# Six layers on one core: where a mean square is taken, which engine takes the last root, and when a turn and eight sums run

## The chip, the cores and the metric

The kernel runs on one core of one Trainium2 chip. The metric is the device time of the program in microseconds (us). The kernel before takes 2828.41 us, the median of three runs (2828.08 to 2828.56).

A core has five instruction queues that run beside each other and meet only at semaphores: PE (TensorE: matmuls and transposes), DVE (VectorE), ACT (ScalarE), POOL (GpSimd) and SP (SyncE, here only a queue of DMAs). A wait stands in the queue: what is behind a waiting instruction on its engine waits too.

## The reference

The input x is 256 rows of 1024 values, all in float32. A first block of four layers is followed by a second block of two. What is computed, cut to the parts that the change touches:

```python
# first block, four layers; the mixer of layer 2 is nsa_attention
h = h + 0.5 * rms_norm(swiglu(rms_norm(h, g[0]), w_in, w_out), g[1])
m = rms_norm(h, g[2]);  m = mixer(m);  h = h + rms_norm(m, g[3])
h = h + 0.5 * rms_norm(swiglu(rms_norm(h, g[4]), w_in, w_out), g[5])

# within nsa_attention: queries, and three pairs of keys and values
q, kc, vc, ks, vs, kw, vw, g_logits = split(h @ w_in)
kcmp = compress(partial_rope(kc), cmp_pe[0], cmp_w1[0], cmp_w2[0])
vcmp = compress(vc, cmp_pe[1], cmp_w1[1], cmp_w2[1])
# compress: blocks of 32 tokens, every 16, plus pe, then silu(flat @ w1) @ w2

# second block, two layers
h = modulate(rmsnorm(x, norm1), sh1, sc1);   x = x + g1 * mixer_2(h)
h2 = modulate(rmsnorm(x, norm2), sh2, sc2);  x = x + g2 * ffn_2(h2)
return rmsnorm(x, final_norm)     # x * rsqrt(mean(x*x) + 1e-6) * weight
```

## The kernel before

**Stages.** There are 16 steps in a row: ffn, diff, ffn, ffn, moba, ffn, ffn, nsa, ffn, ffn, diff, ffn, and then mix2, ffn2, mix2, ffn2 for the second block. Between two steps stands a boundary, which adds the output of a step to the rows H and norms them for the next. The 256 rows are two tiles of 128 rows, t = 0 and t = 1, and a tile's 1024 columns are two halves, h = 0 and h = 1.

**Products.** Every product is taken in three parts: an operand is split into a high part (HI, XH, AH) and what is left of it (LO, XL, AL). Weights come by DMA into four buffers RAW; ACT copies a piece to HI (L1412, or L1419 with a gain), DVE subtracts to get LO (L1843, L1848), and PE multiplies (L698, L704, L788, L757). A piece ("split") has a number n; the function `split(upto)` of ACT and of DVE makes all pieces below `upto` that are not made yet. `st.w0` is the first piece of a step. Six HI and six LO buffers go round, so the HI of piece n waits until PE has used piece n-6.

**A boundary of the second block** is `modulated(b)` on ACT, DVE and POOL. There are four of them within the kernel (into mix2, ffn2, mix2, ffn2), and a last one, b.k == NK, that writes the result. For a tile, DVE adds the output of the step to H (L1934, or L1923 behind an ffn of the first block), half by half. ACT squares each half of H with a sum along the row (L1432, and an ACTIVATION_READ_ACCUMULATOR that writes the sum). DVE weights both halves, M = H * G (L1971), and adds the two sums and 1e-6 (L1974, the mean square v2). POOL takes the root r2 = v2 ** -0.5 (L2455). DVE multiplies M by the root and adds the shift (L1984; L1987 at the end of the kernel), and PE transposes the 128 x 128 pieces of M (L668), from which ACT and DVE make XH and XL (L1438, L1884). PE's first product of the next step needs these. Between the mean square and the use of the root, DVE makes the LO of one piece (L1843) for tile 0; before the squares of tile 0, ACT makes the HI of that piece.

**nsa.** The input product goes in blocks of 512 columns, in the order that NSA_BLOCKS gives. Block 0 is kc and vc, block 1 ks and vs, block 2 kw and vw, blocks 3 and 5 the queries, and block 4 the logits of the gates. POOL copies each head of kc, vc, ks and kw (q = 0 to 3) twice beside each other ("doubled", buffer DT, L2533), PE turns a doubled tile with eight transposes (`doubled(q, u)`, L668), and ACT takes them out of PSUM to XC for q = 0 (keys) and q = 1 (values), and to KSW for q = 2 and 3 (L1560, semaphore s_tn, two counts for each q). Both turns use the same two PSUM banks, so turn q waits until turn q-1 has been taken out (`turned_block`: `e.wait_ge(s_tn, st.c["tn"] + 2 * q)`). DVE adds the positions to XC in eight instructions that write E (L2239), four for the keys (kv = 0) and four for the values (kv = 1), and PE multiplies E with the weights of the compression (`windows`, L1043).

The order of PE, DVE, ACT and POOL is written out by hand in these functions; no scheduler moves anything.

Of the kernel before, what the change touches and what calls it, by code (L numbers as in the profile page):

```python
# [11 lines left out]
ALU = mybir.AluOpType  # L12
ACT = mybir.ActivationFunctionType
# [109 lines left out]
def build(nc, a, out, mods):  # L123
    ctx = ExitStack()
    with ctx:
# [20 lines left out]
        def sem(name):  # L146
            return ctx.enter_context(nc.semaphore(name))
# [164 lines left out]
        s_h = sem("s_h")  # L312
        s_u = sem("s_u")
        s_pv = sem("s_pv")
        s_pw = sem("s_pw")
        s_m = sem("s_m")
        s_rg = sem("s_rg")
# [270 lines left out]
        def stats_of(k, t):  # L588

            c = (k % 2) * 16 + 8 * t  # L590
            return [ST[:, c + j:c + j + 1] for j in range(8)]
# [67 lines left out]
        def _(e):  # L659
# [343 lines left out]
            def nsa(st):  # L1003
# [126 lines left out]
                first_block(st, 512)  # L1130
                later_block(st, 1, 512)
                doubled(0, 0)
                doubled(1, 1)
                later_block(st, 2, 512)
                doubled(2, 0)
                e.wait_ge(s_e, 8)
                windows(0)
# [257 lines left out]
        def _(e):  # L1395
# [89 lines left out]
            def modulated(b):  # L1485

                w = steps[b.k].w0 if b.k < NK else NS
                if b.add == "normed":
                    output_squares(b, 0)
                split(w + 3)  # L1490
                row_squares(b, 0)
                split(w + 4)
                if b.k == NK:
                    row_squares(b, 1)
                    return
                if b.add == "normed":
                    output_squares(b, 1)
                for h in range(2):
                    high(0, h, h, s_fl, b.at["fl"] + h + 1, s_xh)
                row_squares(b, 1)  # L1500
                split(w + 6)
# [327 lines left out]
        def _(e):  # L1829
# [106 lines left out]
            def modulated(b):  # L1936

                k, n = b.k, b.at
                w = steps[k].w0 if k < NK else NS
                if b.mod:  # L1940
                    e.wait_ge(s_g[b.g.buf], 16 * b.g.turn)
                    e.wait_ge(s_g[b.sc.buf], 16 * b.sc.turn)
                    e.scalar_tensor_tensor(out=G[b.g.buf][:, :], in0=G[b.sc.buf][:, :], scalar=1.0, in1=G[b.g.buf][:, :],
                                           op0=ALU.add, op1=ALU.mult).then_inc(s_rg, 1)
                for t in range(2):
                    n0, n1, v2, r2 = stats_of(k, t)[4:8]

                    def beside(h):

                        if t == 1 and k < NK:  # L1950
                            low(0, h, h, s_xh, n["fl"] + h + 1, s_xl)
                            split(w + 4)


                    if b.add == "normed":
                        by_gain(b, t)
                        beside(0)
                        added(b, t)
                        beside(1)
                    else:  # L1960
                        for h in range(2):
                            gated(b, t, h)
                            beside(h)
                    for h in range(2):
                        e.wait_ge(s_h, n["h"] + 2 * t + h + 1)
                        if t == 0 and h == 0:
                            if b.mod:
                                e.wait_ge(s_rg, n["rg"] + 1)
                            else:
                                e.wait_ge(s_g[b.g.buf], 16 * b.g.turn)  # L1970
                        e.tensor_tensor(part(M[:, t, :], h), part(H[:, t, :], h), part(G[b.g.buf], h), ALU.mult  # L1971
                                        ).then_inc(s_u, 1)
                    e.wait_ge(s_sq, b.h_sq[t])
                    e.tensor_scalar(v2, n0, n1, 1e-6, ALU.add, ALU.add).then_inc(s_pv, 1)  # L1974
                    if t == 0:
                        split(w + 3)
                    e.wait_ge(s_pw, b.h_pw[t])
                    if b.mod and t == 0:
                        e.wait_ge(s_g[b.sh.buf], 16 * b.sh.turn)
                    for h in range(2):  # L1980
                        e.wait_ge(s_u, n["u"] + 2 * t + h + 1)
                        m = part(M[:, t, :], h)
                        if b.mod:
                            e.scalar_tensor_tensor(out=m, in0=m, scalar=r2, in1=part(G[b.sh.buf], h),  # L1984
                                                   op0=ALU.mult, op1=ALU.add).then_inc(s_m, 1)
                        else:
                            e.tensor_scalar(m, m, r2, None, ALU.mult).then_inc(s_m, 1)  # L1987
                    if t == 1:
                        split(w + 5)
# [199 lines left out]
            def nsa(st):  # L2189
# [37 lines left out]
                rotated(1)  # L2227

                e.wait_ge(s_nw, 96)
                e.wait_ge(s_tn, c["tn"] + 4)  # L2230
                for kv in range(2):
                    for odd in range(2):
                        hs = slice(64 * odd, 64 * odd + 64)
                        for w in range(2):
# [191 lines left out]
        def _(e):  # L2426
# [141 lines left out]
            for st in steps:  # L2568
                if st.k > 0:
                    folded(bounds[st.k]) if st.fold else modulated(bounds[st.k])  # L2570
                {"ffn": ffn, "ffn2": ffn, "diff": diff, "moba": moba, "nsa": nsa, "mix2": mix2}[st.kind](st)
            modulated(bounds[NK])

            e.wait_ge(s_mods, 16 * sum(len(st.ada) for st in steps))

# [29 lines left out]
```

## Time and profile before

| What | Value |
|---|---|
| Time, median of 3 runs | 2828.41 us (2828.08 to 2828.56) |
| Profiled execution, its own time | 2828.45 us |
| Its span | 2826.6 us |
| PE busy | 2780.7 us, 98% |
| DVE busy | 1855.4 us, 66% |
| ACT busy | 1537.7 us, 54% |
| POOL busy | 185.5 us, 7% |
| DMA | 559.40 MB, mean 198 GB/s |
| Granted clock of PE | 0.999 of full speed |

The span is what the hardware profiler saw between the first and the last instruction; the time is 1.85 us longer. The profile page cuts the span in 40 slices, and PE is busy for nine tenths or more in all of them but the first and the last. A timeline lists, for each engine, when an instruction or a run of like ones began, how long it was busy, and in brackets how long the engine sat idle before it and who released it.

### The profile page before, as it was taken

The page shows a single profiled execution, that of the slowest core. Times are in us where ns is not written, and L with a number is a line of the kernel's source. Part 1 is how long each engine was busy: PE and PEld are TensorE (multiplying, and loading weights), DVE is VectorE, ACT ScalarE, POOL GpSimd, SP SyncE. Part 2 cuts the span into 40 slices and gives each one's busy share as a digit, 9 for nine tenths or more (in the row PEclk, how much of TensorE's full clock was granted, in tenths as well). Part 3 has the DMA queues.
Part 4 walks back from the last instruction along what each step waited for, and adds up shares of the span by engine and source line. Part 5 has one row for each costly group of instructions (what it writes and reads, how often), then busy time and mean ns, then how long its engine had stood idle before and what let it go on. Part 6 is the DMA issues. An engine that isn't in the chain of part 4 may idle for free.

```text
span 2826.6 us, 34708 instructions
## 1 busy us (share of the span) xinstructions
PE 2780.7 (98%) x13354; PEld 2268.8 (80%) x13354; DVE 1855.4 (66%) x2702; ACT 1537.7 (54%) x2658; POOL 185.5 (7%) x302
## 2 busy tenths in 40 slices
PE   8999999999999999999999999999999999999998
PEld 7887788888888888876888888788788788788786
DVE  6766776676567667666776776667754754746654
ACT  6547754654765465456654646665445444444443
POOL 1000100000000000015001001110100000000000
PEclk9999999999999999999999999999999999999999
DMA  8665466576546756661566675366655555655552
GB/s 261 232 213 185 142 218 245 188 235 210 185 141 211 252 186 229 218 204 47 189 222 228 216 260 190 118 211 224 239 204 189 202 190 191 209 192 170 195 186 90
DMA packets 358660, 559.40 MB, mean 198 GB/s; under 512 B 15680, under 2 KB 245056, under 8 KB 358240
## 3 DMA queue, kind: packets, MB, share of 16 engines
q1 hardware_dynamic: 350752, 535.02, 56.1%
q0 software_dynamic: 7600, 21.81, 2.3%
q8 instruction: 106, 1.74, 0.2%
q14 instruction: 58, 0.48, 0.1%
q10 hardware_dynamic: 144, 0.36, 0.0%
HBM read 556.03 MB, written 1.10 MB: 197 GB/s over the span
## 4 chain that ended last, share of the span: by engine, by line
PE 94%; DVE 3%; ACT 1%; issue 1%; POOL 0%; DMA 0%; SPq 0%; DVEq 0%; ACTq 0%; POOLq 0%
PE ps L698 39%; PE ps L788 27%; PE ps L704 20%; PE ps L668 4%; PE ps L869 1%; PE ps L900 1%; ACT SB L1576 1%; ACT JUNK L1432 0%; PE ps L757 0%; POOL ST L2455 0%; PE ps L910 0%; PE ps L877 0%; DVE XL L1884 0%; PE ps L845 0%; DMA RAW<-in_ffn_w_in 0%
## 5 line engine op out<-in xcount | busy, mean ns | idle before, releaser
L698 PE MATMUL ps<-HI,XH 128*128 128x512 f32 x2480 | 983.2, 396 | 3.0 <-DVE LO L1848 2.3
L698 PE MATMUL ps<-LO,XH 128*128 128x512 f32 x2480 | 968.0, 390 | 0.0
L1843 DVE TENSOR_TENSOR LO<-RAW,HI 128x1024 fp32r<-128x1024 f32 x468 | 569.0, 1224 | 341.6 <-ACT HI L1412 338.1
L704 PE MATMUL ps<-HI,XL 128*128 128x512 f32 x2480 | 767.5, 391 | 0.4
L1412 ACT ACTIVATE HI<-RAW 128x1024 fp32r<-128x1024 f32 x468 | 492.8, 1059 | 468.6 <-PE ps L788 314.1
L1848 DVE SCALAR_TENSOR_TENSOR LO<-RAW,GC,HI 128x512 fp32r<-128x512 f32 (+1 forms) x896 | 623.6, 746 | 188.8 <-ACT HI L1419 186.4
L1419 ACT ACTIVATE HI<-RAW,GC 128x512 fp32r<-128x512 f32 (+1 forms) x896 | 587.8, 714 | 153.7 <-PE ps L704 129.3
L704 PEld LDWEIGHTS ps<-HI,XL 128*128 128x128 f32 x2480 | 463.6, 188 | 107.9 <-DVE XL L1884 9.8
L698 PEld LDWEIGHTS ps<-HI,XH 128*128 128x128 f32 x2480 | 466.0, 188 | 100.5 <-DVE LO L1848 3.6
L698 PEld LDWEIGHTS ps<-LO,XH 128*128 128x128 f32 x2480 | 466.2, 188 | 92.0
L788 PE MATMUL ps<-HI,AH 128*128 128x512 f32 x856 | 266.3, 392 | 0.0
L788 PE MATMUL ps<-LO,AH 128*128 128x512 f32 x856 | 263.8, 389 | 0.0
L788 PE MATMUL ps<-HI,AL 128*128 128x512 f32 x856 | 263.7, 389 | 0.0
L788 PEld LDWEIGHTS ps<-HI,AH 128*128 128x128 f32 x856 | 158.8, 188 | 38.5 <-issue 6.9
L788 PEld LDWEIGHTS ps<-LO,AH 128*128 128x128 f32 x856 | 160.7, 188 | 33.7
L788 PEld LDWEIGHTS ps<-HI,AL 128*128 128x128 f32 x856 | 160.7, 188 | 33.6
L1519 ACT ACTIVATE AH<-ps 128x512 fp32r<-128x512 f32 x110 | 65.8, 598 | 190.3 <-PE ps L668 190.3
L2020 DVE TENSOR_TENSOR AL<-ps,AH 128x512 fp32r<-128x512 f32 x110 | 76.0, 691 | 107.0 <-ACT AH L1519 107.0
L1538 ACT ACTIVATE SG<-ps,ST 128x256 f32<-128x256 f32 x176 | 74.1, 472 | 132.6 <-PE ps L704 132.6
L2034 DVE SCALAR_TENSOR_TENSOR AF<-ps,ST,SG 128x256 f32<-128x256 f32 x176 | 77.1, 479 | 84.9 <-ACT SG L1538 84.9
L1878 DVE SCALAR_TENSOR_TENSOR ACC<-RAW,CS,ACC 128x512 f32<-128x512 f32 x168 | 126.2, 751 | 5.1
L2455 POOL TENSOR_TENSOR ST<-ST,NH 128x1 f32<-128x1 f32 x58 | 36.3, 625 | 916.7 <-DVE ST L1974 579.5
(217 smaller groups left out, 2058.4 us busy)
## 6 DMA issues: line engine op xcount, KB each, us to landing
RAW<-in_ffn_w_in SPq DMA_DIRECT2D x350, 512.0 KB, 4.6
RAW<-in_ffn_w_out SPq DMA_DIRECT2D x88, 1024.0 KB, 4.9
RAW<-in_w_ada SPq DMA_DIRECT2D x48, 1024.0 KB, 5.0
RAW<-in_w_in SPq DMA_DIRECT2D x44, 1024.0 KB, 5.0
RAW<-in_w_ffn_in SPq DMA_DIRECT2D x88, 512.0 KB, 4.6
RAW<-in_diff_w_in SPq DMA_DIRECT2D x24, 1024.0 KB, 5.0
RAW<-in_w_ffn_out SPq DMA_DIRECT2D x22, 1024.0 KB, 4.9
RAW<-in_moba_w_in SPq DMA_DIRECT2D x12, 1024.0 KB, 5.1
```

The lines of the kernel that those rows point to most:

```text
L668: i = e.transpose(dst[:, c * P:(c + 1) * P], v, ident)
L698: e.matmul(ps[:, b + t, 0:nw], XH[:, k, t * P:(t + 1) * P], q[s][:, c * nw:(c + 1) * nw], start=(k == 0 and q is HI), stop=False)
L704: i = e.matmul(ps[:, b + t, 0:nw], XL[:, k, t * P:(t + 1) * P], HI[s][:, c * nw:(c + 1) * nw], start=False, stop=(k == 7))
L788: i = e.matmul(ps[:, 4 + 2 * t + nh, :], x(k, t), q[s][:, nh * 512:nh * 512 + 512], start=(k == 0 and q is HI and x is th), stop=(k == chu ...
L1412: e.activation(HI[n % NSPLIT][:, 0:t.width], RAW[t.buf][:, h * t.width:(h + 1) * t.width], ACT.Copy).then_inc(s_hi, 1)
L1419: i = e.activation(HI[n % NSPLIT][:, c * w:(c + 1) * w], RAW[t.buf][:, h * t.width + c * w:h * t.width + (c + 1) * w], ACT.Copy, scale=g[c])
L1538: o = e.activation(SG[:, i, t], ps[:, b + t, 0:S], ACT.Silu, scale=r)
L1843: e.tensor_tensor(LO[n % NSPLIT][:, 0:w], RAW[t.buf][:, at[1] * w:(at[1] + 1) * w], HI[n % NSPLIT][:, 0:w].bitcast(F32), ALU.subtract).the ...
L1848: i = e.scalar_tensor_tensor(out=LO[n % NSPLIT][:, c * w2:(c + 1) * w2], in0=RAW[t.buf][:, at[1] * w + c * w2:at[1] * w + (c + 1) * w2], s ...
L1878: e.scalar_tensor_tensor(out=A, in0=src, scalar=CS[:, kc:kc + 1], in1=A, op0=ALU.mult, op1=ALU.add).then_inc(s_ada, 1)
L2020: e.tensor_tensor(AL[:, 2 * jp:2 * jp + 2, :], ps[:, b, :].rearrange("p (j n) -> p j n", j=2), AH[:, 2 * jp:2 * jp + 2, :].bitcast(F32), A ...
L2034: o = e.scalar_tensor_tensor(out=AF[:, i, t], in0=ps[:, b + t, S:2 * S], scalar=root_of(st, t)[0], in1=SG[:, i, t], op0=ALU.mult, op1=ALU. ...
```

## The change

There are three parts. In nsa, PE's turn of the doubled values, `doubled(1, 1)`, moves from ahead of block 2 into it, behind its first quarter, and the eight sums on DVE wait for the turned keys before the first four and for the turned values before the last four. In `modulated`, DVE adds the mean square between the two halves of the weighting, and ACT no longer makes a HI piece ahead of the squares of tile 0. At the last boundary, the root is taken by a reciprocal on DVE and a square root on ACT, which has loaded the table of that function ahead, and POOL does nothing there.

```diff
+        s_rv = sem("s_rv")
@@ PE, nsa
                 doubled(0, 0)
-                doubled(1, 1)
-                later_block(st, 2, 512)
+                later_block(st, 2, 512, lambda k2: doubled(1, 1) if k2 == 1 else None)
                 doubled(2, 0)
@@ ACT, modulated(b)
-                split(w + 3)
+                if b.k == NK:
+                    e.wait_ge(s_const, 2)
+                    e.activation(stats_of(b.k, 1)[7], ONE[:, :], ACT.Sqrt)
                 row_squares(b, 0)
                 split(w + 4)
                 if b.k == NK:
-                    row_squares(b, 1)
+                    for t in range(2):
+                        if t == 1:
+                            row_squares(b, 1)
+                        r2 = stats_of(b.k, t)[7]
+                        e.wait_ge(s_rv, t + 1)
+                        e.activation(r2, r2, ACT.Sqrt).then_inc(s_pw, 1)
                     return
@@ DVE, modulated(b)
                     for h in range(2):
+                        if h == 1:
+                            e.wait_ge(s_sq, b.h_sq[t])
+                            e.tensor_scalar(v2, n0, n1, 1e-6, ALU.add, ALU.add).then_inc(s_pv, 1)
                         e.wait_ge(s_h, n["h"] + 2 * t + h + 1)
                         ...
                         e.tensor_tensor(part(M[:, t, :], h), part(H[:, t, :], h), part(G[b.g.buf], h), ALU.mult
                                         ).then_inc(s_u, 1)
-                    e.wait_ge(s_sq, b.h_sq[t])
-                    e.tensor_scalar(v2, n0, n1, 1e-6, ALU.add, ALU.add).then_inc(s_pv, 1)
+                    if k == NK:
+                        e.wait_ge(s_pv, n["pv"] + t + 1)
+                        e.reciprocal(r2, v2).then_inc(s_rv, 1)
                     if t == 0:
                         split(w + 3)
                     e.wait_ge(s_pw, b.h_pw[t])
@@ DVE, nsa
-                e.wait_ge(s_tn, c["tn"] + 4)
                 for kv in range(2):
+                    e.wait_ge(s_tn, c["tn"] + 2 * kv + 2)
                     for odd in range(2):
@@ POOL
-            modulated(bounds[NK])
```

PE in nsa, at the start of block 2. DT is the doubled tile; the matmuls of HI_49 and LO_55 are the block's first quarter (piece w0+8), one line pair for each tile of rows. Before:

```order
L668 MATMUL ps<-CST,DT_156 128x128 x16
L698 MATMUL ps<-HI_49,XH 128x512
L698 MATMUL ps<-LO_55,XH 128x512
L698 MATMUL ps<-HI_49,XH 128x512
L698 MATMUL ps<-LO_55,XH 128x512
L704 MATMUL ps<-HI_49,XL 128x512 x2
```

Now:

```order
L669 MATMUL ps<-CST,DT_156 128x128 x8
L699 MATMUL ps<-HI_49,XH 128x512
L699 MATMUL ps<-LO_55,XH 128x512
L699 MATMUL ps<-HI_49,XH 128x512
L699 MATMUL ps<-LO_55,XH 128x512
L705 MATMUL ps<-HI_49,XL 128x512 x2
L699 MATMUL ps<-HI_49,XH 128x512
L699 MATMUL ps<-LO_55,XH 128x512
L699 MATMUL ps<-HI_49,XH 128x512
L699 MATMUL ps<-LO_55,XH 128x512
L705 MATMUL ps<-HI_49,XL 128x512 x2
L669 MATMUL ps<-CST,DT_156 128x128 x8
```

The second eight of the sixteen transposes stand behind twelve matmuls.

DVE at the boundary from mix2 into ffn2, tile 0. G_70 is the weight of the norm, G_68 the shift, LO_57 the low part of piece w0+2 of the next step. Before:

```order
L1934 TENSOR_TENSOR H<-H,M 128x512
L1971 TENSOR_TENSOR M<-H,G_70 128x512 x2
L1974 TENSOR_SCALAR ST<-ST 128x1
L1843 TENSOR_TENSOR LO_57<-RAW_64,HI_51 128x1024
L1984 SCALAR_TENSOR_TENSOR M<-M,ST,G_68 128x512 x2
```

Now:

```order
L1942 TENSOR_TENSOR H<-H,M 128x512
L1982 TENSOR_TENSOR M<-H,G_70 128x512
L1975 TENSOR_SCALAR ST<-ST 128x1
L1982 TENSOR_TENSOR M<-H,G_70 128x512
L1851 TENSOR_TENSOR LO_57<-RAW_64,HI_51 128x1024
L1996 SCALAR_TENSOR_TENSOR M<-M,ST,G_68 128x512 x2
```

The mean square stands one 128x512 product earlier; that product now stands between it and the LO of the piece.

ACT at the same boundary. HI_51 is the high part of piece w0+2, HI_52 of piece w0+3, and JUNK the squares of tile 0. Before:

```order
L1412 ACTIVATE HI_50<-RAW_63 128x1024
L1412 ACTIVATE HI_51<-RAW_64 128x1024
L1432 ACTIVATE JUNK,ST<-H 128x512 x2
L1412 ACTIVATE HI_52<-RAW_64 128x1024
L1438 ACTIVATE XH<-ps 128x4x128 x2
```

Now:

```order
L1412 ACTIVATE HI_50<-RAW_63 128x1024
L1432 ACTIVATE JUNK,ST<-H 128x512 x2
L1412 ACTIVATE HI_51<-RAW_64 128x1024
L1412 ACTIVATE HI_52<-RAW_64 128x1024
L1438 ACTIVATE XH<-ps 128x4x128 x2
```

The squares have changed places with the HI piece ahead of them.

## Rows read from the trace of the kernel before

**Rows 1.** Profile page, part 4: shares of the chain that ended last, by engine.
```profile
PE 94%; DVE 3%; ACT 1%; issue 1%; POOL 0%; DMA 0%; SPq 0%; DVEq 0%; ACTq 0%; POOLq 0%
```

**Rows 2.** Timeline of PE in nsa: start us, busy us, engine, line, operation [idle before].
```profile
1216.22 1.03 PE L668 MATMUL ps<-CST,DT 128*128 128x128 f32 x8
1218.80 1.06 PE L668 MATMUL ps<-CST,DT 128*128 128x128 f32 x8 [1.55 <-ACT XC L1560]
...
1231.62 0.43 PE L1043 MATMUL ps<-QT,E 128*60 128x256 f32 x1
...
1240.79 1.03 PE L668 MATMUL ps<-CST,DT 128*128 128x128 f32 x8
1241.58 0.48 PE L698 MATMUL ps<-HI,XH 128*128 128x512 f32 x1
```

**Rows 3.** Timeline of ACT in nsa, the turned keys taken out.
```profile
1217.58 1.08 ACT L1560 ACTIVATE XC<-ps 128x512 f32<-128x512 f32 x2
```

**Rows 4.** Timeline of DVE in nsa, the eight sums.
```profile
1221.09 7.80 DVE L2239 TENSOR_TENSOR E<-XC,PE 64x480 f32<-64x480 f32 x8 [1.40 <-ACT XC L1560]
```

**Rows 5.** Timeline of POOL in nsa, the doubled keys of the next branch.
```profile
1219.76 1.18 POOL L2533 COPY DT<-TM 128x512 f32<-128x512 f32 x2 [8.17 <-DVE TM L2067]
```

**Rows 6.** Timeline of PE at the boundary from mix2 into ffn2.
```profile
2233.64 1.32 PE L668 MATMUL ps<-CST,M 128*128 128x128 f32 x8 [0.95 <-DVE M L1984]
...
2242.05 1.32 PE L668 MATMUL ps<-CST,M 128*128 128x128 f32 x8 [0.64 <-DVE M L1984]
```

**Rows 7.** Timeline of DVE at the same boundary, tile 0, then tile 1.
```profile
2228.05 0.69 DVE L1934 TENSOR_TENSOR H<-H,M 128x512 f32<-128x512 f32 x1
2228.66 1.28 DVE L1971 TENSOR_TENSOR M<-H,G 128x512 f32<-128x512 f32 x2
2231.03 0.21 DVE L1974 TENSOR_SCALAR ST<-ST 128x1 f32<-128x1 f32 x1 [1.08 <-ACT JUNK L1432]
2231.16 1.22 DVE L1843 TENSOR_TENSOR LO<-RAW,HI 128x1024 fp32r<-128x1024 f32 x1
2232.84 1.41 DVE L1984 SCALAR_TENSOR_TENSOR M<-M,ST,G 128x512 f32<-128x512 f32 x2 [0.46 <-POOL ST L2455]
...
2240.36 0.21 DVE L1974 TENSOR_SCALAR ST<-ST 128x1 f32<-128x1 f32 x1
2241.24 1.42 DVE L1984 SCALAR_TENSOR_TENSOR M<-M,ST,G 128x512 f32<-128x512 f32 x2 [0.67 <-POOL ST L2455]
```

**Rows 8.** Timeline of ACT at the same boundary, tile 0.
```profile
2228.71 1.06 ACT L1412 ACTIVATE HI<-RAW 128x1024 fp32r<-128x1024 f32 x1 [5.80 <-PE ps L788]
2229.68 0.61 ACT L1432 ACTIVATE JUNK<-H 128x512 bf16<-128x512 f32 x1
...
2230.81 0.19 ACT L1432 ACTIVATION_READ_ACCUMULATOR JUNK<-H 128x1 f32 x1
2230.90 1.05 ACT L1412 ACTIVATE HI<-RAW 128x1024 fp32r<-128x1024 f32 x1
```

**Rows 9.** Timeline of POOL at the same boundary, the roots of both tiles.
```profile
2231.33 1.48 POOL L2455 TENSOR_TENSOR ST<-ST,NH 128x1 f32<-128x1 f32 x1 [92.95 <-DVE ST L1974]
2240.65 0.56 POOL L2455 TENSOR_TENSOR ST<-ST,NH 128x1 f32<-128x1 f32 x1 [7.84 <-DVE ST L1974]
```

**Rows 10.** Timeline of ACT and DVE at the boundary from ffn into mix2.
```profile
2029.86 0.63 ACT L1432 ACTIVATE JUNK<-H 128x512 bf16<-128x512 f32 x1
...
2033.39 1.41 DVE L1984 SCALAR_TENSOR_TENSOR M<-M,ST,G 128x512 f32<-128x512 f32 x2 [0.44 <-POOL ST L2455]
```

**Rows 11.** Timeline of DVE at the end of the kernel, tile 1.
```profile
2816.31 0.21 DVE L1974 TENSOR_SCALAR ST<-ST 128x1 f32<-128x1 f32 x1
2817.18 0.88 DVE L1987 TENSOR_SCALAR M<-M,ST 128x512 f32<-128x512 f32 x2 [0.66 <-POOL ST L2455]
```

**Rows 12.** Groups by line and form: busy us, mean ns; the nearest small instructions.
```profile
L2079 DVE RECIPROCAL RC<-SM 128x4 f32<-128x4 f32 x40 | 6.9, 172 | 4.2 <-ACT SB L1576 4.2
L1608 ACT ACTIVATE LS<-LS 128x2 f32<-128x2 f32 x2 | 0.4, 210 | 0.0
```

## The prediction, on record before the result

> **What bounds the kernel now.** I read the chain of waits first: PE holds 94% of it [rows 1]. So only two kinds of time can be won: what PE itself does, which the change leaves alone (it issues the same matmuls and transposes), and the short stretches in which PE stands still, about 2% of the span. For those I read the timeline of PE around each place that the diff touches and looked for its idle brackets, and then the timelines of the engines named as releaser. There are nine such places: one in nsa (idle 1.55 us until ACT has taken the turned keys out, [rows 2]), two at each of the four boundaries that lead into mix2 and ffn2 (idle 0.95 and 0.64 us at the one shown, both until DVE's last product on M, [rows 6]), and the end of the kernel behind PE's last matmul. At the boundaries DVE itself waits for others: 1.08 us for ACT's squares and 0.46 us for the root in tile 0, 0.67 us for the root in tile 1 [rows 7]. Boundaries two, three and four (into ffn2, mix2, ffn2) read alike to 0.02 us; boundary one, behind an ffn of the first block, differs and is worked out apart.
>
> **nsa: the turn moved into block 2.** Before, the second turn starts 2.58 us after the first (1216.22 to 1218.80), while a turn that nobody holds up gives way to the next matmul after 0.79 us (1240.79 to 1241.58) [rows 2]. Now PE goes on with twelve matmuls of block 2, some 2.7 us, and asks for the turned keys at about 1219.8; ACT has them out at 1217.58 + 1.08 = 1218.66 [rows 3]. The wait goes whole: 2.58 - 0.79 = 1.79 us, less a few hundredths for one more change from matmuls to transposes. I take 1.75.
>
> What is late next? The turned values come 0.9 us later than before, so ACT takes them out until about 1222.0. DVE's sums, which began at 1221.09 after an idle 1.40 us, need 7.80 us [rows 4]. The first four can now start at 1219.69, and the last four wait for nothing; the end is about 1227.5. Against them POOL copies two doubled tiles from 1219.76 for 1.18 us [rows 5], which was done with DVE idle and now is beside DVE's sums. If all of it is added to the sums, they end at 1228.7. PE asks for them at 1231.62 - 1.75 = 1229.87 [rows 2]. So the divided wait of the sums is worth nothing by itself and is a cover: had the sums stayed as they were, they would have ended near 1229.7 or later, on PE's heels. Nothing else is queued behind the moved turn that PE needs within the stage. Bounds: 0 (another wait comes up at once) to 1.8.
>
> **Boundaries two to four, tile 0.** ACT now squares before it makes the HI piece. The second half of H is ready at 2228.05 + 0.69 = 2228.74 [rows 7]; a square takes 0.54 us to its read, the read 0.19, and the next HI starts 0.09 behind the read's start, as from 2230.81 to 2230.90 [rows 8]. So the second square starts at 2228.77, its sum is there at 2229.50 (before: 2231.00), and the HI piece runs from 2229.40 to 2230.46 (before from 2228.71). DVE: first half of M from 2228.66, mean square at 2229.53, second half of M from 2229.66 to 2230.34, then the LO piece when HI is there, at 2230.49, and the product with the root 1.13 us later, at 2231.62, if the root is there. Before it was 2232.84 [rows 7]. Tile 0 wins 1.22 us, and the bound has changed: not the root but the HI piece, then its LO, are last.
>
> The root: before, POOL took 1.48 us for it in tile 0 and 0.56 in tile 1 [rows 9]. In tile 0 DVE's LO piece ran from 2231.16 to 2232.38 beside it, and the root ended 0.43 us behind the piece; in tile 1 DVE stood still. Three of the four boundaries show 1.48, 1.47 and 1.48, and boundary one 1.46. I read this as: POOL's root is held until a DVE instruction with both inputs in SBUF, begun before it, is through. Now the second half of M, of that kind, stands there: it ends at 2230.34, so the root ends at 2230.77, before it is needed at 2231.62.
>
> PE's first transposes would come 0.80 us behind DVE's product (2233.64 - 2232.84), at 2232.42; PE's own earlier work reaches to about 2232.6. So PE waits no more there, and DVE, ahead by 1.22, is still what tile 1 hangs on, since its XL pieces gate PE in between.
>
> **Boundaries two to four, tile 1.** DVE is busy without a gap until the mean square at 2240.36, which now comes one product earlier, 0.60 us [rows 7]. From there to the use of the root it was 2241.24 - 2240.36 = 0.88 us. With the root held by the second half of M it is 0.13 + 0.68 + 0.43 + 0.03 = 1.27 us. So tile 1 adds 0.60 + 0.88 - 1.27 = 0.21 us. If the root were not held, it would add 0.60. Bounds from rows: 0.21 (held as beside the LO) and 0.60 (0.56 us as with DVE idle); I take 0.21, since the product on M has the same operation and operand places as the LO piece. PE's second transposes move from 2242.05 to 2240.62; its own work allows 2240.3. Each of these boundaries wins 1.22 + 0.21 = 1.43 us, and three of them 4.3 us.
>
> A rule speaks here against the gain. The Trainium skill, in "SBUF — State Buffer", section "Who interferes with whom", says that a DVE instruction with two SBUF inputs contends with a GpSimd instruction that reads SBUF. The 1.48 against 0.56 us of [rows 9] agree. By that rule the new place of the mean square costs back 0.39 us in each tile 1; without it the sum would be larger by 1.6 us.
>
> **Boundary one.** Here the squares of tile 0 never waited for the HI piece: they start at 2029.86 [rows 10], right when H is there, and HI and LO come behind them. Now the HI piece starts at 2031.15 and the LO at 2032.25, and DVE's product at 2033.38; before it was 2033.39. Tile 0 wins nothing. Tile 1 wins the same 0.21. ACT has two more things ahead of the squares of the second output, ending at 2034.5, before XH is asked of it near 2034.9: covered, with 0.4 us to spare.
>
> **The end.** Before, from mean square to product: 2817.18 - 2816.31 = 0.87 us [rows 11]. Now the mean square waits for the sum at 2815.95 and stands at 2815.98, the second half of M at 2816.11, the reciprocal at 2816.71 for 0.17 us, and ACT's square root for 0.21 [rows 12]; with 0.04 us for each hand-over the product starts at 2817.17. No gain, no loss; tile 0 likewise. The load of the square root's table is issued ahead of the squares, while ACT has been idle since its last piece, and the order of the program shows one load only. An unseen length of these two 128x1 instructions makes it plus or minus 0.2. I count 0.05 won.
>
> **Sum.** 1.75 + 3 x 1.43 + 0.21 + 0.05 = 6.3 us. The profiled execution took 2828.45 us (span 2826.6), the median of the runs is 2828.41, so the two stand together: 2828.4 - 6.3 = 2822.1 us. What a measurement of this kernel can tell from no change is about 0.2%, 5.7 us; the forecast is 0.22%.
>
> **The rivals.**
> 1. The root is not held by the product on M. For it: that product is 0.68 us, not 1.22, and no row shows it beside a root. Against it: same operation, same memory on both inputs. Four tiles 1 win 0.39 more: 2820.5 us.
> 2. In tile 0 the root, held by the product on M, misses the 0.15 us gap ahead of the LO piece and is held by that too, until 0.43 behind its end: 2232.14 instead of 2231.62. For it: the gap is small. Against: DVE stands idle in it. Four times 0.53 us, 2.1 lost of 6.3: 2824.3 us.
> 3. nsa gives nothing back: the sums, beside POOL's copies, or the second weights of the compression arrive late. For it: only 1.2 us lie between the sums' worst end and PE. Then 1.75 is lost: 2823.9 us.
> 4. Slower. HI of piece w0+2, now behind the squares, is what DVE's queue stands on ahead of M at all four boundaries. Each us that it starts late is a us for PE. The gain of 6.3 us is used up when it starts 1.6 us late at each, from 2231.0 on; it is slower by 0.2% from 3.0 us late. At 3.1 us late: 2834.5 us. Against it: PE's release for this piece was there at 2228.71 [rows 8], 0.7 us before the new start.
>
> **How the numbers follow.** Forecast (2822.1, itself 2821.3 to 2822.9): 0.55. Rival 1: 0.14. Rival 2: 0.12. Rival 3: 0.10. Rival 4: 0.02; 0.07 are left for a mixture of small losses, mostly between 2823 and 2827. The range reaches from rival 1 to rival 2: 2820.3 to 2824.7. Faster by over 0.2% means under 2822.75: most of the forecast's share (0.48), all of rival 1, a little of the rest: 0.63. Within 0.2%: 0.35. Slower: 0.02.
>
> **What would show it.** In the profile after: no idle bracket ahead of the second turn in nsa, and the sums ending by 1229; at boundaries two to four no idle ahead of PE's first transposes, DVE's product in tile 0 right behind the LO piece, with ACT's HI as releaser of that piece; a root in tile 1 of about 0.95 us, with PE idle still some 0.3 us ahead of the second transposes. A root of 0.56 there is rival 1; a root of 2.2 us in tile 0 is rival 2; an idle bracket ahead of the first L1043 in nsa is rival 3; an LO piece that starts past 2231.2 in tile 0 is rival 4. The forecast is wrong if ACT does not take the squares as soon as H is written, or if the later stages give the won time back.

## The result, and the profile after

The changed kernel takes 2817.1 us (median of five runs, 2816.58 to 2817.69) against 2828.56 us for the kernel before on the same chip (2828.08 to 2829.05): a ratio of 0.9958, interval 0.9946 to 0.9971. It is faster, as forecast, but by 11.5 us where 6.3 were forecast, and it lies below the stated range. The profiled executions have spans of 2826.6 us before and 2815.0 us now, both at a granted clock of 0.999, so the clock has no part in it.

Page of the changed kernel, parts 1 and 4 (busy us and share by engine; the chain that ended last):

```profile
PE 2780.1 (99%) x13354; PEld 2268.9 (81%) x13354; DVE 1855.1 (66%) x2704; ACT 1539.0 (55%) x2662; POOL 185.1 (7%) x300
...
PE 95%; DVE 3%; ACT 1%; issue 1%; DMA 0%; POOL 0%; SPq 0%; DVEq 0%; ACTq 0%
```

PE's share of the chain went from 94% [rows 1] to 95%: PE's work is the same, and less stands around it.

To find where the 11.5 us come from I set each matmul and transpose of the two traces beside its partner and read how its start moves (start after minus start before, us; minus is earlier). At nsa and the boundaries the reading is taken ahead of the place and again behind it, where PE runs on without a wait:

| Stretch | what PE's start moves by |
|---|---|
| first 15 us, waiting for the first loads | +0.61 |
| nsa | -1.74 |
| boundary one, into mix2 | -0.26 |
| boundary two, into ffn2 | -1.42 |
| boundary three, into mix2 | -1.45 |
| boundary four, into ffn2 | -1.45 |
| all the rest, in small steps | -0.24 |
| last matmul of PE | -5.95 in all |
| last matmul to the end of the span | 12.99 before, 7.38 after: -5.6 |

The last row of the table is the surprise: half of the gain lies behind PE's last matmul, where the forecast had counted 0.05 us. First the stretches that went as forecast.

**nsa.** Timelines of PE, ACT, DVE and POOL of the changed kernel in nsa:

```profile
1216.66 1.03 PE L669 MATMUL ps<-CST,DT 128*128 128x128 f32 x8
1220.28 1.03 PE L669 MATMUL ps<-CST,DT 128*128 128x128 f32 x8
...
1218.02 1.08 ACT L1568 ACTIVATE XC<-ps 128x512 f32<-128x512 f32 x2
1221.35 1.09 ACT L1568 ACTIVATE XC<-ps 128x512 f32<-128x512 f32 x2 [2.25 <-PE ps L669]
...
1220.05 8.25 DVE L2252 TENSOR_TENSOR E<-XC,PE 64x480 f32<-64x480 f32 x8
...
1220.20 2.48 POOL L2546 COPY DT<-TM 128x512 f32<-128x512 f32 x2 [8.17 <-DVE TM L2079]
```

The second turn has no idle bracket any more (1.55 us in [rows 2]). DVE's sums start with no idle ahead of them (1.40 us in [rows 4]), while ACT takes the values out only from 1221.35. Sums and POOL's copies now run beside each other and both are longer: 8.25 us against 7.80 [rows 4], and 2.48 against 1.18 [rows 5].

**Boundary two.** The same place as [rows 6 to 9]; timelines of PE, ACT, DVE (tile 0, then tile 1) and POOL:

```profile
2230.95 1.21 PE L669 MATMUL ps<-CST,M 128*128 128x128 f32 x8
2239.02 1.32 PE L669 MATMUL ps<-CST,M 128*128 128x128 f32 x8 [0.41 <-DVE M L1996]
...
2227.83 2.00 ACT L1412 ACTIVATE HI<-RAW 128x1024 fp32r<-128x1024 f32 x2
...
2227.95 0.22 DVE L1975 TENSOR_SCALAR ST<-ST 128x1 f32<-128x1 f32 x1 [0.19 <-ACT JUNK L1432]
2228.08 0.68 DVE L1982 TENSOR_TENSOR M<-H,G 128x512 f32<-128x512 f32 x1
2228.91 1.22 DVE L1851 TENSOR_TENSOR LO<-RAW,HI 128x1024 fp32r<-128x1024 f32 x1
2230.05 1.41 DVE L1996 SCALAR_TENSOR_TENSOR M<-M,ST,G 128x512 f32<-128x512 f32 x2
...
2236.95 0.21 DVE L1975 TENSOR_SCALAR ST<-ST 128x1 f32<-128x1 f32 x1
2238.21 1.42 DVE L1996 SCALAR_TENSOR_TENSOR M<-M,ST,G 128x512 f32<-128x512 f32 x2 [0.45 <-POOL ST L2468]
...
2228.26 0.94 POOL L2468 TENSOR_TENSOR ST<-ST,NH 128x1 f32<-128x1 f32 x1 [91.45 <-DVE ST L1975]
2237.24 0.94 POOL L2468 TENSOR_TENSOR ST<-ST,NH 128x1 f32<-128x1 f32 x1 [8.04 <-DVE ST L1975]
```

PE's first transposes wait for nothing (0.95 us before), the second for 0.41 us (0.64 before, some 0.3 forecast). DVE's 1.08 us for the squares is 0.19, and its product in tile 0 stands right behind the LO piece. Both roots take 0.94 us: 1.48 and 0.56 in [rows 9]. In tile 1 the step from the mean square to the product is 2238.21 - 2236.95 = 1.26 us.

**Behind the last matmul.** The instructions that close the program all carry one line, L125. Of the kernel before, some of them (duration in ns, then first and last start in us):

```profile
L125 POOLq EVENT_SEMAPHORE  x2: 17/17/17, 2826.1 to 2826.5; - x2
L125 PEldq DRAIN  x1: 4267/4267/4267, 2809.4 to 2809.4; - x1
L125 POOLq DRAIN  x1: 9352/9352/9352, 2816.7 to 2816.7; - x1
L125 SPq DRAIN  x1: 7/7/7, 2820.9 to 2820.9; - x1
```

The same of the changed kernel:

```profile
L125 POOLq EVENT_SEMAPHORE  x2: 17/17/17, 2814.8 to 2814.9; - x2
L125 PEldq DRAIN  x1: 4267/4267/4267, 2803.4 to 2803.4; - x1
L125 POOLq DRAIN  x1: 10535/10535/10535, 2625.5 to 2625.5; - x1
L125 SPq DRAIN  x1: 7/7/7, 2814.8 to 2814.8; - x1
```

Each engine ends its queue with a DRAIN, and two semaphore instructions of POOL stand behind all of them. Before, SP, which waits for the output's last bytes, is through at 2820.9, but POOL's DRAIN starts at 2816.7, beside the last root, and takes 9.35 us: the program waits for it until 2826.1. After, POOL has had no root or wait since 2625 (two DMA issues end at 2626.5), its DRAIN is long over, and the two semaphores stand right behind SP's. Of the 5.6 us in the table, 2826.06 - 2820.88 = 5.2 are this wait for POOL; 0.3 are the closing semaphores (from the last DRAIN's end to the span's end 0.52 us before, 0.21 now), and 0.1 is the last product, which starts 3.46 us behind PE's last matmul instead of 3.59.

### The profile page after: what moved, and what is told of

It reads as the page before. It is cut to its first block, busy times and chain, and to the rows that moved or that the text cites. A ratio compares the mean times of both kernels' runs of the same rounds, so it can differ in the third digit from the quotient of the medians.

```text
span 2815.0 us, 34712 instructions
## 1 busy us (share of the span) xinstructions
PE 2780.1 (99%) x13354; PEld 2268.9 (81%) x13354; DVE 1855.1 (66%) x2704; ACT 1539.0 (55%) x2662; POOL 185.1 (7%) x300
## 3 DMA queue, kind: packets, MB, share of 16 engines
q8 instruction: 106, 1.74, 0.2%
## 4 chain that ended last, share of the span: by engine, by line
PE 95%; DVE 3%; ACT 1%; issue 1%; DMA 0%; POOL 0%; SPq 0%; DVEq 0%; ACTq 0%
PE ps L699 40%; PE ps L789 27%; PE ps L705 20%; PE ps L669 4%; PE ps L870 1%; PE ps L901 1%; ACT SB L1584 1%; PE ps L758 1%; ACT JUNK L1432 0%; PE ps L911 0%; DVE M L1996 0%; DMA RAW<-in_ffn_w_in 0%; PE ps L878 0%; DVE XL L1892 0%; PE ps L846 0%
## 5 line engine op out<-in xcount | busy, mean ns | idle before, releaser
L2515 POOL DMA_DIRECT2D mods<-ROW x24 | 11.6, 484 | 1252.4 <-DVE ROW L2058 1252.4
```

## The experiments

### The end: POOL's closing DRAIN

**The kernel before with the change at its end alone.** The last two roots come from DVE's reciprocal and ACT's square root; nsa and the four boundaries stay as before.

```diff
 # DVE, after the mean square, k == NK only
+e.reciprocal(r2, v2).then_inc(s_rv, 1)
 # ACT, ahead of the squares: a first square root, which loads its table
+e.wait_ge(s_const, 2)
+e.activation(stats_of(b.k, 1)[7], ONE[:, :], ACT.Sqrt)
 # ACT, behind the squares of tile t
+e.wait_ge(s_rv, t + 1)
+e.activation(r2, r2, ACT.Sqrt).then_inc(s_pw, 1)
 # POOL, the last two roots
-modulated(bounds[NK])
```

> The kernel before with the end of the change alone: the last two roots are taken by a reciprocal on DVE and a square root on ACT, and POOL has no work behind its DMAs at 2632 us. Theory A (POOL's closing drain): in the kernel before, the profile shows a DRAIN of POOL of 9.35 us that starts at 2816.7, beside its last root, and ends at 2826.06, 5.2 us behind everything else; in the changed kernel it starts at 2625 and is long over. The end alone then wins 5.5 to 5.8 us: 2822.9 us. Theory B (as the prediction had it: the end is worth 0.05 us, and the 5.1 us not foreseen lie in the stages between): 2828.4 us.

Measured: 2823.02 us, ratio 0.9983 (0.9974 to 0.9991). That is 5.2 us off the 2828.25 of before on that chip. All boundaries and nsa are as before there, so the end alone is worth 5.2 us. From the last matmul to the end of the span it is 7.20 us, against 12.99. Closing rows of this kernel:

```profile
L125 POOLq DRAIN  x1: 10812/10812/10812, 2631.8 to 2631.8; - x1
L125 SPq DRAIN  x1: 7/7/7, 2820.7 to 2820.7; - x1
```

SP is through 0.2 us earlier than before (2820.9), and the span now ends with it, at 2820.9.

**The changed kernel with the last two roots back on POOL.**

```diff
 # POOL, behind its last stage
+modulated(bounds[NK])
 # DVE, ACT: no reciprocal, no square root at the end
```

> The changed kernel with the last two roots back on POOL (ACT loads no table at the end, DVE takes no reciprocal, the mean square stays between the halves). Theory A (drain): a drain of 9.35 us begins beside the last root, near 2810.3 us, and ends near 2819.7; root held by the second half of M takes 0.94. The span grows by 5.3 to 6.0 us and the time is 2822.4 to 2823.1, about what the prediction named, since all its other terms stand. Theory B: the end is worth nothing, 2817.1 us, at most 0.4 more for the two roots.

Measured: 2822.38 us, 0.9979 (0.997 to 0.9988), 5.3 us above the changed kernel's 2817.1. The two were measured on different chips; when each is set against the kernel before on its own chip, the difference is 5.6 us. Closing rows of this kernel:

```profile
L125 POOLq DRAIN  x1: 9730/9730/9730, 2811.2 to 2811.2; - x1
L125 SPq DRAIN  x1: 7/7/7, 2815.7 to 2815.7; - x1
```

SP is through at 2815.7 and the span ends at 2821.4, 0.5 us behind POOL's 2811.2 + 9.7 = 2820.9. From the last matmul to the end of the span it is 13.09 us.

Is it the root, some property of POOL's arithmetic, or the late end of POOL's queue as such? Two kernels take that apart.

**The changed kernel with a late wait and a 128x1 fill on POOL**, which nobody uses.

```diff
 # POOL, behind its last stage
+e.wait_ge(s_pv, bounds[NK].at["pv"] + 2)
+e.memset(NH[:, 0:1], -0.5)
```

> The changed kernel, and POOL waits for the mean square of the last tile and then sets one column of a constant that nobody reads any more (128x1, 0.1 us). No root on POOL. Theory A1 (the drain costs its 9.35 us behind any late instruction of POOL): it starts near 2810.3 and ends near 2819.6, and the time is 2817.1 + 4.9 = 2822.0. Theory A2 (the root's power is what the drain has to wait for): the drain is short or hidden, 2817.1 us.

**The same with the wait alone**, no instruction behind it.

```diff
 # POOL, behind its last stage
+e.wait_ge(s_pv, bounds[NK].at["pv"] + 2)
```

> The changed kernel, and POOL only waits for the mean square of the last tile, with no instruction behind the wait. Theory A3 (the drain's length is counted from the end of POOL's queue, whether or not it has worked): 9.35 us from 2810.2, time 2821.9 us. Theory A4 (the drain pays for work that was in flight, and there is none): 2817.1 us.

Measured: 2821.67 us (0.9977, 0.9968 to 0.9986) with the fill, 2822.16 us (0.9978, 0.9969 to 0.9987) with the bare wait. Closing rows of the kernel with the fill, then of the one with the bare wait:

```profile
L125 POOLq DRAIN  x1: 8884/8884/8884, 2810.9 to 2810.9; - x1
...
L125 POOLq DRAIN  x1: 8884/8884/8884, 2810.5 to 2810.5; - x1
L125 SPq DRAIN  x1: 7/7/7, 2815.0 to 2815.0; - x1
```

A wait is enough: one that does no work, put where POOL's queue then ends late, brings most of the loss back. How much depends on what is compared. As the medians stand it costs 5.1 us with the bare wait and 4.6 with the fill; against the kernel before on each one's own chip 5.4 and 4.9; and between the traces, from PE's last matmul to the end of the span, 4.5 us (11.83 and 11.85 us against 7.38). The last is what the DRAIN can claim.

One other cause of a late end shows in these traces. In the profiled executions of the last three kernels (roots back, fill, bare wait), and not in the changed kernel's, the granted clock is 0.5 (1.2 GHz) for 3.4 us near 1815 us, and PE comes out of that stretch 0.6 to 1.0 us late. Just ahead of it PE had stood idle for some 1.06 and 0.26 us between short runs of transposes and matmuls, as it does there in the kernel before at full clock; why the clock fell is not shown. Such a stretch of 3.4 us also stands near 2035 us in the traces of the tile 0 root and of the turn moved alone, and near 291 us in that of the reciprocal first. So differences of some tenths of a us between these kernels are not to be read as the edit's.

**The changed kernel with the root of tile 0 alone on POOL.** This asks how early POOL's queue must end.

```diff
 # POOL, behind its last stage
+v2, r2 = stats_of(NK, 0)[6:8]
+e.wait_ge(s_pv, bounds[NK].at["pv"] + 1)
+root(r2, v2)
 # DVE, ACT: reciprocal and square root for tile 1 only
```

> The changed kernel with only the first of the last two roots back on POOL: tile 0's is a power on POOL, tile 1's stays a reciprocal on DVE and a square root on ACT. Theory A (the drain has a length of its own, 8.9 to 9.8 us, from the last thing that POOL does or waits for): it starts near 2805.4 and ends near 2814.8, beside the landing of the output, and the time is 2817.1 to 2817.7. Theory C (what costs is any root of POOL in the last stage, wherever it stands, or the drain reaches to the end of the other engines and then on): the 5.3 us come back whole or half, 2819.8 to 2822.4.

Measured: 2817.71 us, 0.9962 (0.9948 to 0.9975), runs from 2817.38 to 2818.25. Closing rows:

```profile
L125 POOLq DRAIN  x1: 9739/9739/9739, 2805.8 to 2805.8; - x1
L125 SPq DRAIN  x1: 7/7/7, 2815.8 to 2815.8; - x1
```

POOL's DRAIN ends at 2805.76 + 9.74 = 2815.5, SP's stands at 2815.8: the long DRAIN is there and costs nothing, since it is just covered by the last output. The median is 0.6 us above the changed kernel's and the runs of the two overlap; the 5 us are not there. So what counts is when POOL's queue ends: here 10 us ahead of SP's DRAIN is enough, and 4.4 to 4.5 us ahead, as in the two kernels before, is not.

### nsa and the boundaries, part by part

**The kernel before with the nsa part alone.**

```diff
-doubled(1, 1)
-later_block(st, 2, 512)
+later_block(st, 2, 512, lambda k2: doubled(1, 1) if k2 == 1 else None)
 # DVE
-e.wait_ge(s_tn, c["tn"] + 4)
 for kv in range(2):
+    e.wait_ge(s_tn, c["tn"] + 2 * kv + 2)
```

> The kernel before with the nsa part alone: the turn of the doubled values inside block 2, and the sums of keys and of values waiting apart. Theory (the prediction's step): PE's idle 1.55 us goes and nothing else comes up, 1.75 us are won, 2826.5 against a before of 2828.25. Rival (the stage gives it back): 2828.25.

Measured: 2826.58 us, 0.9994 (0.9985 to 1.0002): 1.8 us under the 2828.42 of before on that chip.

**The kernel before with the turn moved, and the sums still waiting for both products.** The prediction had called the divided wait "worth nothing by itself" and "a cover".

```diff
-doubled(1, 1)
-later_block(st, 2, 512)
+later_block(st, 2, 512, lambda k2: doubled(1, 1) if k2 == 1 else None)
```

> The kernel before with the turn of the doubled values moved behind the keys' sums, and nothing else: the eight sums of the keys and the eight of the values still share the old wait for all four products. Theory: what holds TensorE in nsa is where the turn stands on it and ScalarE's copies behind it, not the shared wait; the divided wait only covers the case in which the values' product is late. Then the time is that of both nsa edits together, 2826.6 us, within 0.3 us. Rival: VectorE's sums come later by the shared wait and TensorE waits for them, which costs back about 1 us of the 1.8: 2827.6 us or more.

There are four sums of the keys and four of the values, not eight of each, and the old wait is for both turns; the turn stands behind the first quarter of block 2.

Measured: 2828.23 us, 0.9999 (0.999 to 1.0007). The theory said 2826.6, so it falls: the time is the rival's, "2827.6 us or more". The way to it is another, though. Timelines of DVE, SP and PE of this kernel, and its loads of the second compression weights:

```profile
1221.62 7.77 DVE L2238 TENSOR_TENSOR E<-XC,PE 64x480 f32<-64x480 f32 x8 [2.40 <-ACT XC L1559]
...
1230.86 0.37 SPq L647 DMA_DIRECT2D RAW<-in_nsa_w_in  x1
...
1229.44 0.43 PE L1043 MATMUL ps<-QT,E 128*60 128x256 f32 x1
1246.87 0.43 PE L1043 MATMUL ps<-QT,E 128*60 128x256 f32 x1 [1.72 <-DMA TM<-in_nsa_cmp_w]
...
L633 SPq DMA_DIRECT2D TM<-in_nsa_cmp_w x2: 582/1072/1562, 1235.8 to 1236.4; - x2
DMA to landing us min/median/max: 8.3/9.4/10.4
```

The same rows of the kernel with both nsa edits:

```profile
1229.23 0.37 SPq L647 DMA_DIRECT2D RAW<-in_nsa_w_in  x1
...
L633 SPq DMA_DIRECT2D TM<-in_nsa_cmp_w x2: 582/1118/1653, 1234.1 to 1234.8; - x2
DMA to landing us min/median/max: 8.3/8.8/9.2
```

The first use of the sums, at 1229.44, still has no idle bracket: the sums end just at 1229.39, "on PE's heels" as worked out. What is late is something behind them. DVE's next LO pieces stand behind the sums, and SP's load of the next weights waits until such a piece has freed its RAW buffer: it is issued at 1230.86 against 1229.23. SP's queue is in order, so the loads of the second compression weights come later too, the last at 1236.4 against 1234.8, and lands at 1236.4 + 10.4 = 1246.8. PE asked for it at 1246.87 - 1.72 = 1245.15. That is rival 3's mechanism, "the second weights of the compression arrive late", and it costs back the whole gain: PE is 1.75 us earlier behind the moved turn, waits 1.72 us here, and is 0.13 us later than before behind it. The median says 0.2 us faster, which cannot be told from nothing. (With both edits it lands at 1234.8 + 9.2 = 1244.0 and is asked for at 1245.4.) Why this transfer takes 10.4 us and not 9.2 is not settled; the next weights' load is issued beside it.

**The kernel before with ACT's squares ahead of the HI piece alone.**

```diff
-split(w + 3)
 row_squares(b, 0)
 split(w + 4)
```

> The kernel before with ACT's squares ahead of the HI piece at the boundaries of the second block; DVE adds the mean square behind both halves as before, and POOL takes all roots. Theory: at boundaries two to four the squares' sums are there 1.5 us earlier, the bound of tile 0 becomes the HI piece and its LO, DVE's product comes 1.2 us earlier, and PE's wait before the first transposes goes; tile 1 and boundary one stay. 3 x 1.2 = 3.6 us won: 2824.6. Rival (the gain is in the mean square's place): less than 1 us, 2827.3 or more.

Measured: 2824.38 us, 0.9986 (0.9977 to 0.9995), 4.0 us under before. Timelines of DVE (tile 0), POOL and PE at boundary two:

```profile
2230.02 1.23 DVE L1842 TENSOR_TENSOR LO<-RAW,HI 128x1024 fp32r<-128x1024 f32 x1 [0.41 <-ACT HI L1412]
2231.17 1.41 DVE L1983 SCALAR_TENSOR_TENSOR M<-M,ST,G 128x512 f32<-128x512 f32 x2
...
2229.70 0.56 POOL L2454 TENSOR_TENSOR ST<-ST,NH 128x1 f32<-128x1 f32 x1 [91.80 <-DVE ST L1973]
...
2232.07 1.22 PE L668 MATMUL ps<-CST,M 128*128 128x128 f32 x8
2240.37 1.32 PE L668 MATMUL ps<-CST,M 128*128 128x128 f32 x8 [0.64 <-DVE M L1983]
```

PE moves by 1.22, 1.20 and 1.20 us at boundaries two to four and by 0.04 at boundary one: 3.6 us at the three, all in tile 0. Tile 1 keeps its 0.64 us of idle. The mean square stands behind both halves of M here, so DVE waits for the HI piece (0.41 us) while POOL takes the root in 0.56, although the LO piece starts 0.32 us into it. In the profiled execution PE is 0.38 us early from the first stage on, which may be the rest of the 4.0.

**The kernel before with the mean square between the halves of M alone.**

```diff
 for h in range(2):
+    if h == 1:
+        e.wait_ge(s_sq, b.h_sq[t])
+        e.tensor_scalar(v2, n0, n1, 1e-6, ALU.add, ALU.add).then_inc(s_pv, 1)
     # ... M = H * G, half h
-e.wait_ge(s_sq, b.h_sq[t])
-e.tensor_scalar(v2, n0, n1, 1e-6, ALU.add, ALU.add).then_inc(s_pv, 1)
```

> The kernel before with the mean square between the two halves of the weighting; ACT makes the HI piece ahead of the squares as before, and POOL takes all roots, the last two too. Tile 0 of boundaries two to four: the second half of M now has to wait for the squares until 2231.0, runs to 2231.8, and the LO piece follows without a gap. If the root slips in between them it ends near 2232.3 and DVE's product comes at 2232.9, 0.05 later than before; if it is held by both it ends near 2233.4 and the product comes 0.6 later, three times or four. Tile 1 wins 0.2 at each boundary and loses 0.0 at the end. So 2827.5 if it slips in, 2829.3 to 2829.7 if it is held by both.

Measured: 2827.65 us, 0.9996 (0.9987 to 1.0005). POOL at boundary two, both tiles:

```profile
2230.48 0.94 POOL L2456 TENSOR_TENSOR ST<-ST,NH 128x1 f32<-128x1 f32 x1 [92.95 <-DVE ST L1967]
2239.24 0.94 POOL L2456 TENSOR_TENSOR ST<-ST,NH 128x1 f32<-128x1 f32 x1 [7.82 <-DVE ST L1967]
```

The root of tile 0 is not held a second time, by the LO piece that follows the second half of M here with no gap between: it ends 0.94 us from its start, 0.43 us behind the product's end, though the LO piece has run since 2230.91. This kernel's 0.8 us is inside what can be told from no change. In its trace PE wins 0.25 and 0.22 us at the two tiles of boundary one and 0.23 to 0.28 at tile 1 of the others, and loses 0.05 to 0.07 at tile 0 of these, as the case in which the root slips in between had it.

### Towards a faster version

With POOL's DRAIN gone from the end, what follows the last product sets it. Two versions try to win there.

**Reciprocal straight behind the mean square**, ahead of the second half of M.

```diff
 # k == NK, within the weighting, h == 1
 e.tensor_scalar(v2, n0, n1, 1e-6, ALU.add, ALU.add).then_inc(s_pv, 1)
+e.wait_ge(s_pv, n["pv"] + t + 1)
+e.reciprocal(r2, v2).then_inc(s_rv, 1)
```

> The changed kernel with VectorE's reciprocal at the end put straight behind the mean square, ahead of the second half of M instead of behind it. Since no root is on GpSimd there, what follows the last matmul now sets the end. Theory: ScalarE's square root starts earlier by the length of one half of M (0.68 us) less what it then waits, and the last product by some 0.2 us in tile 1: 2816.7 us (2816.4 to 2817.0). Rival: the end is still set by something that does not follow the last product, and the time stays at 2817.1 us.

**And the last tile's output in two halves.**

```diff
-e.dma_start(out[0, P:2 * P, :], M[:, 1, :])
+for h in range(2):
+    e.wait_ge(s_m, bounds[NK].at["m"] + 3 + h)
+    e.dma_start(out[0, P:2 * P, h * 512:(h + 1) * 512], part(M[:, 1, :], h))
```

> The version before this one, and tile 1's output sent in two halves, each as soon as its product is written, instead of in one transfer of 512 KB. Theory: the last transfer is half as long, and its last bytes land about 0.5 us earlier: 2816.2 us (2815.8 to 2816.6). Rival: the fixed part of a transfer is all that counts behind the last product, or the third transfer's issue costs as much as is won: 2816.7 us.

Measured: 2817.0 us (2816.77 to 2817.7) and 2816.76 us (2816.41 to 2817.38), against 2817.1 for the changed kernel (2816.58 to 2817.69). Neither can be told from it, and they ran on another chip. Timeline of DVE at the end, tile 1, in the changed kernel:

```profile
2809.96 0.21 DVE L1975 TENSOR_SCALAR ST<-ST 128x1 f32<-128x1 f32 x1 [0.19 <-ACT JUNK L1432]
2810.69 0.15 DVE L1986 RECIPROCAL ST<-ST 128x1 f32<-128x1 f32 x1
2811.11 0.88 DVE L1999 TENSOR_SCALAR M<-M,ST 128x512 f32<-128x512 f32 x2 [0.27 <-ACT ST L1502]
```

and with the reciprocal first:

```profile
2810.75 0.21 DVE L1975 TENSOR_SCALAR ST<-ST 128x1 f32<-128x1 f32 x1 [0.19 <-ACT JUNK L1432]
2811.00 0.16 DVE L1978 RECIPROCAL ST<-ST 128x1 f32<-128x1 f32 x1
2811.67 0.88 DVE L1999 TENSOR_SCALAR M<-M,ST 128x512 f32<-128x512 f32 x2
```

From mean square to product it is 1.15 us, then 0.92. From the last matmul to the end of the span it is 7.38 us in the changed kernel, 7.11 with the reciprocal first, 6.75 with halves as well: the traces show the small gains (0.27 and 0.36 us, where 0.4 and 0.5 of time had been expected), and the spread of the runs hides them.

## Why the prediction was wrong, and where it was right

**The step that failed is "The end".** It said "No gain, no loss" of the way from mean square to product, and counted 0.05 us. Its working followed the product, tile by tile, as though the span ended a fixed time behind it. The term measured 5.2 us as an edit alone, 5.3 us when taken back, and 5.6 us between the two traces. The mechanism was missing, not mis-sized: the kernel before does not end with its output but with POOL's closing DRAIN of 9.35 us, which began beside the last root. Added to the sum, 6.3 + 5.2 = 11.5 us, as measured.

The rows stood in the trace of before. I had read the chain and DVE's timeline [rows 1, 11], and neither shows a closing instruction. Two numbers should have stopped me: the last product is done by 2817.18 + 0.88 = 2818.06 [rows 11], the span ends at 2826.6, and 8.5 us is a long way for one output of 512 KB that lands 2.6 us behind its issue (`out<-M` in the trace of before). In the changed kernel the same stretch is 2815.0 - (2811.11 + 0.88) = 3.0 us.

**The product itself.** The forecast had it late by as much as the mean square was early. It took 1.15 us from the mean square (0.87 before, 1.19 worked out). Against PE's last matmul the product starts 0.13 us earlier: worth next to nothing, as said. (The list of places at the head of the prediction is ten long, not nine; all ten are worked out.)

**nsa.** 1.75 us forecast; 1.74 between the traces, 1.8 as an edit alone. The sums were to end between 1227.5 and 1228.7; they do at 1227.75 with the nsa part alone and at 1228.30 in the changed kernel. Wrong were the words "worth nothing by itself" and "a cover" for the divided wait. Without it the gain is 0.2 us, in the noise, by way of DVE's LO piece, SP's queue and the compression weights. The prediction looked at what waits for the sums and not at what stands behind them on DVE; it did not change the sum, because the change makes both edits.

**Boundaries two to four, tile 0.** 1.22 us each forecast; 1.21, 1.21 and 1.22 in the changed kernel, 1.20 to 1.22 with the squares first alone. As forecast the HI piece, then its LO, came last on DVE, and PE's first transposes had no idle left.

**Boundaries two to four, tile 1.** 0.21 us each forecast; 0.21, 0.24 and 0.23 measured. With tile 0 they make 1.42 to 1.45, forecast 1.43.

**The held root.** Forecast 0.95 us behind the product on M, measured 0.93 to 0.94 in tile 1 of all four boundaries, 0.41 to 0.42 us behind the product's end, as before behind an LO piece (0.41 to 0.43). It is 0.55 to 0.56 where DVE stands still, and also 0.56 in tile 0 with the squares first alone, where the LO piece begins 0.32 us after the root. So "begun before it" in the prediction's reading is borne out too. Rival 1 (0.56) and rival 2 (held twice in tile 0) both fall; the root in tile 0 of boundary two is 0.94. The rule of the Trainium skill, "SBUF — State Buffer", section "Who interferes with whom", which the prediction weighed, agrees with these rows: 0.94 us where a DVE instruction with two SBUF inputs has begun ahead of the root, 0.56 where none has.

**Boundary one.** 0.21 us forecast, 0.26 measured (0.03 in tile 0, 0.23 in tile 1). **Rival 4** (HI piece late) fell: the LO piece at boundary two starts at 2228.91, and since PE is 1.58 us early there, that is 2230.49 on the clock of before, as worked out.

So the terms ahead of the end, 1.75 + 4.29 + 0.21 = 6.25 us, came as 1.74 + 4.32 + 0.26 = 6.32 us between the traces, and the end gave 5.6 us where 0.05 were counted. The 0.61 us by which PE starts later is not the change's: the first stages are the same in all these kernels, and in the eleven others set beside the kernel before it is -0.38 to +0.90 us.

## What to carry to other kernels

Ask first what the span ends with: set the end of the last product and of the output beside the end of the span, and read each engine's closing instruction. If POOL's queue ends within some 9 to 10 us of the end, as it did here, its closing DRAIN is on the path, and moving POOL's last instruction, or a wait that nothing needs, out of the last 10 us is worth more than several stalls of PE. And when a wait is loosened or left tight, look at what is queued behind it on its engine, down to the buffers and the in-order queue of loads that those free, not only at who waits for its result.

## What the hardware showed that I had not expected

- POOL's closing DRAIN is long even where nothing is left to do: 8.88 us behind a bare wait or a 128x1 fill. Behind a root it reads 9.35 us (the kernel before) or 9.73 to 9.74, because it begins beside the root; its end lies 8.91 us behind the root's end in all seven kernels that end POOL's queue with a root. Where the queue ended with DMA issues long before, it is 9.9 to 10.9 us. The other engines': PE 4.27 us, DVE 0.80 to 0.92, ACT 0.23 to 0.75, SP 0.007. What POOL does in that time the trace does not show, and no run here tells it.
- The DRAIN of ACT is 0.75 us where its last instructions are a square and the read of its sum, 0.23 where it is the square root on 128x1.
- A root on POOL that has been held by one DVE instruction is not held by the next one, even when that follows without a gap (0.94 us). Nor is a root held by one that begins 0.32 us into it (0.56 us).
